# Attention over pairs of items: a turn's transposes, scores and V products in another order

## The chip, the cores and the metric

The kernel runs on one core of one Trainium2 chip. The metric is the device time in microseconds of one launch, lower is better. TensorE (PE) multiplies and transposes, VectorE (DVE), ScalarE (ACT) and GpSimd (POOL) do the rest, and each engine works through its own list of instructions in the order written; semaphores tie the lists together.

## What is computed

Two layers of a transformer block and then a third block, on 256 tokens of width 1024, all in float32. The change concerns the attention inside the first two layers. In the first layer these are 8 heads of attention on selected keys and 8 heads of causal attention; in the second, 16 heads with three branches, of which two (selected and window keys) go through the changed code and the third, on compressed keys, joins them:

```
s = jnp.where(mask, s, NEG_INF)
m = jnp.max(s, axis=-1, keepdims=True)
p = jnp.where(mask, jnp.exp(s - m), 0.0)
return p / jnp.maximum(jnp.sum(p, axis=-1, keepdims=True), TINY)
...
s_s = jnp.einsum('bqgjd,bgqmd->bgjqm', qrc, kg).astype(jnp.float32) * scale
p_s = masked_softmax(s_s, ...)
o_s = jnp.einsum('bgjqm,bgqmd->bqgjd', p_s.astype(vg.dtype), vg)
...
o = gc[..., 0:1] * o_c + gc[..., 1:2] * o_s + gc[..., 2:3] * o_w
```

## The kernel before

Every engine has its own program, written out by hand; no scheduler moves anything. Large products run through `product`: weights land by DMA in a ring of three tiles, ScalarE and VectorE split each into a high and a low part (`hi` L958, `lo` L1456, 2048 columns each), and TensorE multiplies three times (L2358 to L2360) into PSUM banks.

Between such products stand the two attention stages, `attention` in the programs of PE, DVE and ACT and `scale_probs` in POOL's. Their work is a list of *items*, 16 in the first layer and 32 in the second. An item has two branches of scores, 128 queries against 128 or 256 keys each. In the first layer an item is one head with both halves of the queries, 128 + 256 = 384 columns. In the second it is one head and one half of the queries with the two kinds of keys: 256 columns for the first half of the queries, 512 for the second, and pairs of the one and the other take turns.

The loop runs over t = 0, 2, 4, ...; one pass is called *turn t*. In it TensorE does four things for different pairs, so that the pairs overlap:

- the scores S of items t and t+1 (L2451), into one PSUM bank per item (bank 6 for even items, bank 7 for odd); they wait until VectorE has masked all earlier items;
- in the second layer, `between`: at turns 2 and 4 the transposes of the compressed branch's probabilities (L2716), which wait for VectorE (`compressed_prob`, L2041 to L2046);
- the transposes T(t-4) and T(t-3) of the probabilities (L2461), into bank 4 for even items and bank 5 for odd. They wait until GpSimd has scaled the item, and until the bank's last tenant, item t-6 or t-5, has been copied out (`turn_free`);
- the V products PV(t-6, t-5) (L2476; L2468 first adds the compressed branch), from the copies, into one of four banks of heads.

VectorE masks the scores (L1624; it also takes their maximum), `weighs` each item (the reciprocal of its sum, L1613, times its gate in the second layer, L1616), and copies the even items' transposes out of bank 4 (L1635). ScalarE takes the exponentials (L1025) and copies the odd items' transposes out of bank 5 (L1035). GpSimd multiplies the probabilities by the weight (L801). The buffer of a copy is free again when the V products of two items before are done, so copy(t-4) and copy(t-3) wait for PV(t-6, t-5). Scores, masked scores and transposes have two buffers each, probabilities four. When a bank of heads is complete (every 4 items in the first layer, 8 in the second), ScalarE rounds it (L1041) and VectorE subtracts (L1643): the *handover* of a bank to the next product.

Other work is hung into the turns. First layer: the search for best keys on VectorE at turns 4 and 6, half a weight tile at turns 8 and 16. Second layer: softmax of the compressed branch at turns 0 to 3, and one weight tile (ScalarE after turn 30, VectorE in turn 32).

Of the kernel before, what the change touches and what calls it, by code (L numbers as in the profile page):

```python
# [32 lines left out]
F32 = mybir.dt.float32  # L33
# [203 lines left out]
def build(nc, a, out):  # L237
    ctx = ExitStack()
    with ctx:
# [710 lines left out]
        def _(act):  # L950
# [62 lines left out]
            def attention(items, run, banks, apart=False, between=None):  # L1013

                n, per = run.n, run.per
                for t in range(0, n + 6, 2):
                    if t < n:
                        for i in (t, t + 1):
                            it, g = items[i], run.first + i
                            act.wait_ge(item_masked, g + 1)  # L1020
                            if i >= 4:
                                act.wait_ge(turned, run.batch + i - 3)
                            for m in range(2):
                                a_, b_ = it.at[m], it.at[m] + it.branches[m].nk
                                ins = act.activation(run.prob[g % 4][:, a_:b_], run.masked[g % 2][:, a_:b_], ACT.Exp, scale=-1.0,  # L1025
                                                     bias=item_min[:, 2 * i + m:2 * i + m + 1],
                                                     accum_out=item_sum[:, 2 * i + m:2 * i + m + 1])
                            ins.then_inc(exped, 1)
                    if 0 <= t - 4 < n:
# [5 lines left out]
                        act.activation(run.probt[1][:, 0:w], TB[(run.batch + i) % 2][:, 0:w], ACT.Copy).then_inc(turn_act, 1)  # L1035
                    if between:
                        between(t)
                    if t >= 6 and (t - 4) % per == 0:
                        k = banks[(t - 4) // per - 1]
                        act.wait_ge(pved, run.outs + t - 4)  # L1040
                        act.activation(ahi[:, bank_chunks(k, apart), :], G[k][:, :].rearrange("p (k t) -> p k t", k=2),  # L1041
                                       ACT.Copy).then_inc(heads_hi, 1)
# [407 lines left out]
        def _(dve):  # L1450
# [154 lines left out]
            def attention(items, run, banks, apart=False, between=None, ahead=None):  # L1605

                n, per = run.n, run.per
                for t in range(0, n + 6, 2):
                    for i in (t, t + 1):
                        if 2 <= i < n + 2:  # L1610
                            inv = item_inv[:, 2 * i - 4:2 * i - 2]
                            dve.wait_ge(exped, run.first + i - 1)
# [23 lines left out]
                    if between:  # L1636
                        between(t)
                        between(t + 1)
# [1338 lines left out]
```

## Time and profile before

| | us |
|---|---|
| median of 3 runs | 1389.55 |
| lowest, highest | 1386.38, 1393.16 |
| span of the profiled execution | 1388.2 |
| TensorE busy in it | 1303.7 |
| VectorE, ScalarE, GpSimd busy | 1001.5, 750.1, 183.6 |
| attention of the first layer | 129.3 to 162.9 of the span |
| attention of the second layer | 500.0 to 568.5 of the span |

For the profiled execution the page gives the span, from its first instruction to its last, and no other time. A row of a timeline has the start, the busy time, the engine, the line, output and inputs, shapes, and in brackets how long the engine sat idle before it and what ended that. Records of one engine overlap a little, so what an instruction costs its engine is the distance to the next start. The TensorE clock is given as a share of full speed, which is 2.4 GHz; 0.50 is 1.2 GHz. A matmul on float32 leaves two records.

### The profile page before, as it was taken

How to read it: one execution, taken by the hardware profiler on the slowest of the kernel's cores; microseconds unless marked ns; L12 is line 12 of the kernel's file. 1: busy time of each engine (PE TensorE's matmuls, PEld its weight loads, DVE VectorE, ACT ScalarE, POOL GpSimd, SP SyncE). 2: the span in 40 equal slices, each digit the busy share in tenths (PEclk: the TensorE clock that was granted, in tenths of full speed). 3: DMA queues.
4: the chain of work that ended last, by engine and by line, in shares of the span. 5: the costliest groups of instructions: out<-in, count | busy, mean ns of one | idle time of the engine just before them, and what ended most of it. 6: DMA issues, size and time to landing. Idle time of an engine off the chain costs nothing.

```text
span 1388.2 us, 18236 instructions
## 1 busy us (share of the span) xinstructions
PE 1303.7 (94%) x6687; PEld 1075.9 (78%) x6687; DVE 1001.5 (72%) x1526; ACT 750.1 (54%) x951; POOL 183.6 (13%) x325
## 2 busy tenths in 40 slices
PE   6998898999999988889999999999979999999996
PEld 5876577888887876777888878877768888888885
DVE  5877776655555776666655558878589898989896
ACT  5654645444444347455444445484447777767674
POOL 0641301000000425120000000240124000000000
PEclk9999999999999979999999999999989999999999
DMA  8552143655656310235655664545649898999890
GB/s 281 177 171 77 58 125 121 213 181 183 190 171 182 116 43 2 77 109 170 221 181 182 193 192 149 185 146 191 272 157 359 329 358 311 370 311 368 311 365 33
DMA packets 122934, 271.85 MB, mean 196 GB/s; under 512 B 15190, under 2 KB 68588, under 8 KB 108268
## 3 DMA queue, kind: packets, MB, share of 16 engines
q1 hardware_dynamic: 122728, 270.84, 57.2%
q8 instruction: 46, 0.75, 0.2%
q14 instruction: 28, 0.23, 0.1%
q10 hardware_dynamic: 132, 0.03, 0.0%
HBM read 269.80 MB, written 1.05 MB: 195 GB/s over the span
## 4 chain that ended last, share of the span: by engine, by line
PE 83%; DVE 9%; ACT 4%; issue 2%; POOL 1%; DMA 0%; SPq 0%; DVEq 0%; ACTq 0%
PE bank L2358 24%; PE bank L2360 24%; PE bank L2359 24%; DVE t_wlo L1456 2%; PE bank L2836 1%; ACT t_whi L958 1%; PE bank L2425 1%; PE bank L2461 1%; PE bank L2476 1%; PE bank L2434 1%; DVE t_z L1624 1%; PE bank L2509 1%; PE bank L2451 1%; PE bank L2542 1%; PE bank L2896 1%
## 5 line engine op out<-in xcount | busy, mean ns | idle before, releaser
L1456 DVE TENSOR_TENSOR t_wlo<-t_raw,t_whi 128x2048 fp32r<-128x2048 f32 (+2 forms) x143 | 316.6, 2227 | 124.0 <-ACT t_whi L958 122.9
L2358 PE MATMUL bank<-t_whi,t_ahi 128*128 128x512 f32 (+3 forms) x808 | 316.7, 392 | 12.4 <-DVE t_wlo L1456 3.9
L2358 PE MATMUL bank<-t_whi,t_bhi 128*128 128x512 f32 (+1 forms) x800 | 311.2, 389 | 4.4 <-issue 4.1
L2360 PE MATMUL bank<-t_whi,t_alo 128*128 128x512 f32 (+3 forms) x808 | 311.8, 386 | 0.0
L2359 PE MATMUL bank<-t_wlo,t_ahi 128*128 128x512 f32 (+3 forms) x808 | 311.8, 386 | 0.0
L958 ACT ACTIVATE t_whi<-t_raw 128x2048 fp32r<-128x2048 f32 (+3 forms) x144 | 263.8, 1843 | 80.2 <-PE bank L2360 76.5
L2360 PE MATMUL bank<-t_whi,t_blo 128*128 128x512 f32 (+1 forms) x800 | 305.3, 382 | 0.0
L2359 PE MATMUL bank<-t_wlo,t_bhi 128*128 128x512 f32 (+1 forms) x800 | 304.7, 381 | 0.0
L2358 PEld LDWEIGHTS bank<-t_whi,t_ahi 128*128 128x128 f32 x808 | 152.3, 188 | 47.5 <-issue 7.0
L2358 PEld LDWEIGHTS bank<-t_whi,t_bhi 128*128 128x128 f32 x800 | 150.5, 188 | 35.3 <-issue 6.8
L2360 PEld LDWEIGHTS bank<-t_whi,t_alo 128*128 128x128 f32 x808 | 152.2, 188 | 30.3
L2359 PEld LDWEIGHTS bank<-t_wlo,t_ahi 128*128 128x128 f32 x808 | 152.3, 189 | 28.7
L2360 PEld LDWEIGHTS bank<-t_whi,t_blo 128*128 128x128 f32 x800 | 150.3, 188 | 29.8
L2359 PEld LDWEIGHTS bank<-t_wlo,t_bhi 128*128 128x128 f32 x800 | 150.6, 188 | 27.3
L1486 DVE TENSOR_TENSOR t_wlo<-t_raw,t_whi 128x2048 fp32r<-128x2048 f32 x48 | 109.4, 2290 | 17.4 <-ACT t_whi L971 17.2
L971 ACT ACTIVATE t_whi<-t_raw 128x2048 fp32r<-128x2048 f32 x48 | 92.1, 1920 | 38.4 <-PE bank L2360 38.4
L1486 DVE TENSOR_TENSOR t_wlo<-t_memo,t_whi 128x2048 fp32r<-128x2048 f32 x33 | 75.5, 2291 | 14.6 <-ACT t_whi L971 14.4
L971 ACT ACTIVATE t_whi<-t_memo 128x2048 fp32r<-128x2048 f32 x34 | 65.1, 1918 | 26.3 <-PE bank L2360 26.3
L1486 DVE TENSOR_TENSOR t_wlo<-t_feat,t_whi 128x2048 fp32r<-128x2048 f32 x32 | 73.1, 2289 | 3.5 <-ACT t_whi L971 3.3
L971 ACT ACTIVATE t_whi<-t_feat 128x2048 fp32r<-128x2048 f32 x32 | 61.4, 1918 | 23.7 <-PE bank L2360 23.7
L1076 ACT ACTIVATE t_shared<-bank,t_half_scale 128x256 f32<-128x256 f32 x44 | 18.5, 470 | 72.4 <-PE bank L2360 69.2
L1080 ACT ACTIVATE t_ahi<-bank 128x512 fp32r<-128x512 f32 x22 | 13.2, 600 | 69.7 <-PE bank L2542 69.7
(422 smaller groups left out, 1404.1 us busy)
## 6 DMA issues: line engine op xcount, KB each, us to landing
t_raw<-in_ffn_w_in SPq DMA_DIRECT2D x88, 512.0 KB, 4.6
t_raw<-in_ffn_w_out SPq DMA_DIRECT2D x22, 1024.0 KB, 4.9
t_raw<-in_w_in SPq DMA_DIRECT2D x18, 1024.0 KB, 5.1
t_raw<-in_exp_w_up SPq DMA_DIRECT2D x18, 1024.0 KB, 6.9
t_raw<-in_exp_w_gate SPq DMA_DIRECT2D x15, 1024.0 KB, 7.3
t_raw<-in_exp_w_down SPq DMA_DIRECT2D x15, 1024.0 KB, 6.8
t_memo<-in_exp_w_down SPq DMA_DIRECT2D x14, 1024.0 KB, 7.1
t_feat<-in_exp_w_gate SPq DMA_DIRECT2D x12, 1024.0 KB, 6.4
```

The lines of the kernel that those rows point to most:

```text
L958: act.activation(whi[slot][:, 0:n], raw[slot][:, 0:n], ACT.Copy).then_inc(hi_done, 1)
L971: act.activation(whi[u % RING][:, :], RAW[slot], ACT.Copy).then_inc(hi_done, 1)
L1076: act.activation(silu[:, c, 0, :], up_bank(b, j, c)[:, 0:FB], ACT.Tanh, scale=half_scale[:, c:c + 1]).then_inc(ff_tanh, 1)
L1456: dve.tensor_tensor(wlo[slot][:, 0:n], raw[slot][:, 0:n], whi[slot][:, 0:n].bitcast(F32), ALU.subtract).then_inc(lo_done, 1)
L1486: dve.tensor_tensor(wlo[u % RING][:, :], RAW[plan.raw_slot(u)], whi[u % RING][:, :].bitcast(F32), ALU.subtract).then_inc(lo_done, 1)
L1624: ins = dve.tensor_tensor_reduce(run.masked[g % 2][:, s_], SCB[g % 2][:, s_], b_.bias, -it.scale, -TAKEN, ALU.add, ALU.min, item_min[:, 2 ...
L2358: pe.matmul(dst, lhi, rhi_, start=start, stop=False)
L2359: pe.matmul(dst, lhi, rlo_, start=False, stop=False)
L2360: return pe.matmul(dst, llo, rhi_, start=False, stop=stop)
L2425: ins = pe.transpose(bank[:, T * n + P * c:T * n + P * c + P], src(c, 2 * b + n), ident[:, :])
L2434: ins = pe.transpose(bank[:, T * n + P * c:T * n + P * c + P], jobs[2 * b + n](c), ident[:, :])
L2451: ins = pe.matmul(SCB[(run.first + i) % 2][:, it.at[m]:it.at[m] + b_.nk], b_.q, b_.k, start=True, stop=True)
```

## The change

It reorders the work of a turn on three engines and removes nothing. Numbers of operations and their sizes stay.

TensorE's turn becomes: T(t-4), S(t, t+1), `between`, PV(t-6, t-5), T(t-3). In turn 4 of the second layer `between` comes first of all. In ScalarE's turn the copy of item t-3 stands between the exponentials of items t and t+1. In VectorE's turn come both masks, the copy of item t-4, and then the weighing of items t-1 and t (before: of t-2 and t-1, ahead of the masks). Masks now wait by themselves for the exponentials that read their buffer. In the second layer the work hung into VectorE's turn comes ahead of the weighing, in the first behind it. The handover starts a turn later on ScalarE, at the head of its turn, and two turns later on VectorE, between the two masks.

```diff
@@ ACT
-                for t in range(0, n + 6, 2):
+                for t in range(0, n + 8, 2):
+                    if t >= 8 and (t - 6) % per == 0:
+                        k = banks[(t - 6) // per - 1]
+                        act.wait_ge(pved, run.outs + t - 6)
+                        act.activation(ahi[:, bank_chunks(k, apart), :], G[k][:, :].rearrange("p (k t) -> p k t", k=2),
+                                       ACT.Copy).then_inc(heads_hi, 1)
                     if t < n:
...
+                        exp_item(t)
                     if 0 <= t - 4 < n:
                         i = t - 3
                         act.wait_ge(turned, run.batch + i + 1)
...
+                    if t < n:
+                        exp_item(t + 1)
                     if between:
                         between(t)
...
@@ DVE
+                for t in range(0, n + 10, 2):
+                    if t < n:
+                        mask_item(t)
+                    if t >= 10 and (t - 8) % per == 0:
...
+                        dve.wait_ge(heads_hi, run.banks + bank_)
+                        dve.tensor_tensor(alo[:, bank_chunks(k, apart), :], G[k][:, :].rearrange("p (k t) -> p k t", k=2),
+                                          ahi[:, bank_chunks(k, apart), :].bitcast(F32), ALU.subtract).then_inc(heads_lo, 1)
+                    if t < n:
+                        mask_item(t + 1)
                     if ahead:
                         ahead(t)
                     if 0 <= t - 4 < n:
...
-                    if between:
+                    if between and apart:
                         between(t)
                         between(t + 1)
...
+                    for i in (t - 1, t):
+                        if 0 <= i < n:
+                            weigh_item(i)
+                    if between and not apart:
+                        between(t)
+                        between(t + 1)
...
@@ PE
                 for t in range(0, n + 6, 2):
+                    if between and t == 4:
+                        between(t)
+                    if 0 <= t - 4 < n:
+                        turn_item(t - 4)
                     if t < n:
...
-                    if between:
+                    if between and t != 4:
                         between(t)
-                    if 0 <= t - 4 < n:
-                        for i in (t - 4, t - 3):
-                            pe.wait_ge(prob_scaled, run.outs + i + 1)
...
                     if 0 <= t - 6 < n:
                         two = (t - 6, t - 5)
...
+                    if 0 <= t - 4 < n:
+                        turn_item(t - 3)
```

`mask_item` (DVE) is the old mask with one more wait, `exped` for the item two before; `weigh_item` and `exp_item` (ACT) are the old lines; `turn_item` (PE) is the old transposes of one item, with its two waits. Lines behind the change shift: S is L2486, T L2470, PV L2504 with L2496, the copy on VectorE L1657, weighing L1632 and L1635, the handover on VectorE L1645, a weight tile L1462.

TensorE, second layer, a short turn and the long one behind it. Banks 6 and 7 take scores, 4 and 5 transposes, 2 is a bank of heads. Before:

```order
L2451 MATMUL bank6<-t_feat 128x128
L2451 MATMUL bank7<-t_feat 128x128
L2451 MATMUL bank6<-t_z,t_feat 128x128
L2451 MATMUL bank7<-t_z,t_feat 128x128
L2461 MATMUL bank4<-t_ident,t_feat 128x128 x2
L2461 MATMUL bank5<-t_ident,t_feat 128x128 x2
L2468 MATMUL bank2<-t_shared,t_z 64x128 x2
L2476 MATMUL bank2<-t_shared,t_z 64x128 x8
L2451 MATMUL bank6<-t_feat 128x256
L2451 MATMUL bank7<-t_feat 128x256
```

And now:

```order
L2470 MATMUL bank4<-t_ident,t_feat 128x128 x2
L2486 MATMUL bank6<-t_feat 128x128
L2486 MATMUL bank7<-t_feat 128x128
L2486 MATMUL bank6<-t_z,t_feat 128x128
L2486 MATMUL bank7<-t_z,t_feat 128x128
L2496 MATMUL bank2<-t_shared,t_z 64x128 x2
L2504 MATMUL bank2<-t_shared,t_z 64x128 x8
L2470 MATMUL bank5<-t_ident,t_feat 128x128 x2
L2470 MATMUL bank4<-t_ident,t_feat 128x128 x4
L2486 MATMUL bank6<-t_feat 128x256
```

The transposes into bank 4 moved ahead of the scores, those into bank 5 behind the V products.

TensorE, second layer, turns 2 to 4; the rows that read `t_ident,t_z` are the compressed branch's transposes. Before:

```order
L2716 MATMUL bank<-t_ident,t_z 128x128 x4
L2451 MATMUL bank<-t_feat 128x128 x2
L2451 MATMUL bank<-t_z,t_feat 128x128 x2
L2716 MATMUL bank<-t_ident,t_z 128x128 x4
L2461 MATMUL bank<-t_ident,t_feat 128x128 x4
```

And now:

```order
L2746 MATMUL bank<-t_ident,t_z 128x128 x8
L2470 MATMUL bank<-t_ident,t_feat 128x128 x2
L2486 MATMUL bank<-t_feat 128x128 x2
L2486 MATMUL bank<-t_z,t_feat 128x128 x2
L2470 MATMUL bank<-t_ident,t_feat 128x128 x6
```

Both compressed transposes and T(0) stand ahead of the scores of items 4 and 5.

VectorE, second layer, from the copy of item 26 to the end. Before:

```order
L1635 COPY t_shared<-bank4 128x512
L1613 RECIPROCAL t_item_inv<-t_item_sum 128x2
L1616 TENSOR_TENSOR t_item_inv<-t_item_inv,t_z 128x2
L1613 RECIPROCAL t_item_inv<-t_item_sum 128x2
L1616 TENSOR_TENSOR t_item_inv<-t_item_inv,t_z 128x2
L1635 COPY t_shared<-bank4 128x256
L1456 TENSOR_TENSOR t_wlo1<-t_raw1,t_whi1 128x2048
L1635 COPY t_shared<-bank4 128x512
```

And now:

```order
L1657 COPY t_shared<-bank4 128x512
L1632 RECIPROCAL t_item_inv<-t_item_sum 128x2
L1635 TENSOR_TENSOR t_item_inv<-t_item_inv,t_z 128x2
L1632 RECIPROCAL t_item_inv<-t_item_sum 128x2
L1635 TENSOR_TENSOR t_item_inv<-t_item_inv,t_z 128x2
L1645 TENSOR_TENSOR t_alo<-bank0,t_ahi 128x2x256
L1657 COPY t_shared<-bank4 128x256
L1462 TENSOR_TENSOR t_wlo1<-t_raw1,t_whi1 128x2048
L1632 RECIPROCAL t_item_inv<-t_item_sum 128x2
L1635 TENSOR_TENSOR t_item_inv<-t_item_inv,t_z 128x2
```

The weighing of item 31, the last, now stands behind the weight tile, and a handover came in from an earlier turn.

## Rows read from the trace of the kernel before

**Rows 1.** The page, busy time, share and instructions by engine.
```profile
PE 1303.7 (94%) x6687; PEld 1075.9 (78%) x6687; DVE 1001.5 (72%) x1526; ACT 750.1 (54%) x951; POOL 183.6 (13%) x325
```

**Rows 2.** Stretches: length, busy PE, PEld, DVE, ACT, POOL; clock, DMA share, GB/s.
```profile
129.30:162.90 33.60, 23.05 (x211) 15.33 (x209) 25.09 (x110) 23.24 (x78) 16.16 (x32) 0.95 0.09 31
500.00:568.50 68.50, 56.41 (x501) 42.01 (x500) 45.40 (x228) 42.42 (x153) 30.78 (x64) 0.84 0.03 12
510.00:515.00 5.00, 4.07 (x16) 2.61 (x16) 3.01 (x17) 2.10 (x10) 3.09 (x6) 0.50 0.00 0
...
518.45:553.97 35.52, 30.89 (x335) 22.98 (x333) 24.93 (x145) 25.68 (x101) 21.36 (x44) 1.00 0.01 2
```

**Rows 3.** TensorE's timeline, second layer, a long turn and a short one.
```profile
521.26 0.70 PE L2451 MATMUL bank<-t_feat 64*128 64x256 f32 x4
...
522.32 1.09 PE L2461 MATMUL bank<-t_ident,t_feat 128*128 128x128 f32 x8
...
524.21 0.49 PE L2451 MATMUL bank<-t_feat 64*128 64x128 f32 x4
...
525.15 0.41 PE L2461 MATMUL bank<-t_ident,t_feat 128*128 128x128 f32 x2 [0.23 <-DVE t_shared L1635]
525.89 0.41 PE L2461 MATMUL bank<-t_ident,t_feat 128*128 128x128 f32 x2 [0.33 <-issue]
...
527.48 0.70 PE L2451 MATMUL bank<-t_feat 64*128 64x256 f32 x4
```

**Rows 4.** VectorE's timeline beside them: masks, copies, weighing, handover.
```profile
522.42 0.42 DVE L1624 CUSTOM_DVE_ANT_0 t_z<-bank,t_causal 128x256 f32<-128x256 f32 x1 [0.30 <-PE bank L2451]
...
523.11 0.16 DVE L1613 RECIPROCAL t_item_inv<-t_item_sum 128x2 f32<-128x2 f32 x1
...
524.32 0.69 DVE L1635 COPY t_shared<-bank 128x512 f32<-128x512 f32 x1 [0.16 <-PE bank L2476]
524.93 0.15 DVE L1613 RECIPROCAL t_item_inv<-t_item_sum 128x2 f32<-128x2 f32 x1
...
525.19 0.28 DVE L1624 CUSTOM_DVE_ANT_0 t_z<-bank,t_causal 128x128 f32<-128x128 f32 x1
...
525.61 0.16 DVE L1613 RECIPROCAL t_item_inv<-t_item_sum 128x2 f32<-128x2 f32 x1
...
527.65 0.42 DVE L1635 COPY t_shared<-bank 128x256 f32<-128x256 f32 x1 [1.24 <-PE bank L2476]
528.58 0.69 DVE L1643 TENSOR_TENSOR t_alo<-bank,t_ahi 128x512 fp32r<-128x512 f32 x1 [0.51 <-ACT t_ahi L1041]
```

**Rows 5.** TensorE's timeline, the scores behind a handover.
```profile
531.25 0.49 PE L2451 MATMUL bank<-t_feat 64*128 64x128 f32 x4 [0.81 <-DVE t_item_min L1624]
```

**Rows 6.** Second layer, turn 4: TensorE's scores of items 4 and 5; VectorE's first mask.
```profile
508.50 0.80 PE L2451 MATMUL bank<-t_feat 64*128 64x128 f32 x4 [1.25 <-DVE t_item_min L1624]
...
510.51 0.28 DVE L1624 CUSTOM_DVE_ANT_0 t_z<-bank,t_causal 128x128 f32<-128x128 f32 x1
```

**Rows 7.** Second layer, the end: T(28) on TensorE, the weight tile on VectorE and ScalarE.
```profile
558.43 0.41 PE L2461 MATMUL bank<-t_ident,t_feat 128*128 128x128 f32 x2 [1.50 <-DVE t_shared L1635]
...
562.67 2.28 DVE L1456 TENSOR_TENSOR t_wlo<-t_raw,t_whi 128x2048 fp32r<-128x2048 f32 x1
...
559.22 1.90 ACT L958 ACTIVATE t_whi<-t_raw 128x2048 fp32r<-128x2048 f32 x1
```

**Rows 8.** First layer: TensorE's timeline from turn 12; then two stretches with the clock.
```profile
148.85 1.48 PE L2451 MATMUL bank<-t_feat 64*128 64x128 f32 x8 [0.17 <-DVE t_item_min L1624]
...
151.86 0.93 PE L2451 MATMUL bank<-t_feat 64*128 64x128 f32 x8
...
156.33 0.52 PE L2461 MATMUL bank<-t_ident,t_z 128*128 128x128 f32 x3 [1.63 <-DVE t_feat L1635]
...
143.30:146.50 3.20, 1.47 (x14) 0.91 (x13) 3.17 (x13) 2.78 (x11) 1.90 (x4) 1.00 0.00 0
146.50:148.00 1.50, 1.50 (x11) 1.17 (x13) 1.23 (x6) 0.34 (x1) 0.29 (x1) 0.54 0.01 5
```

More of the change, by code:

```diff
@@ L1035, in attention @@
                         act.activation(run.probt[1][:, 0:w], TB[(run.batch + i) % 2][:, 0:w], ACT.Copy).then_inc(turn_act, 1)
+                    if t < n:
+                        exp_item(t + 1)
                     if between:
                         between(t)
[L1038 to L1042, printed above, removed]
             def mem_attention(run, banks, first_out):
@@ new lines, in mask_item @@
+                def mask_item(i):
+                    it, g = items[i], run.first + i
+                    dve.wait_ge(scored, g + 1)
+                    if i >= 2:
+                        dve.wait_ge(exped, g - 1)
+                    for m, b_ in enumerate(it.branches):
+                        s_ = slice(it.at[m], it.at[m] + b_.nk)
+                        ins = dve.tensor_tensor_reduce(run.masked[g % 2][:, s_], SCB[g % 2][:, s_], b_.bias, -it.scale,
+                                                       -TAKEN, ALU.add, ALU.min, item_min[:, 2 * i + m:2 * i + m + 1])
+                    ins.then_inc(item_masked, 1)
@@ L2441, in attention, with turn_item @@
                 n = run.n
+                def turn_item(i):
+                    pe.wait_ge(prob_scaled, run.outs + i + 1)
+                    bank = turn_free(run.batch + i)
+                    for b in range(items[i].width // P):
+                        ins = pe.transpose(bank[:, P * b:P * b + P], run.prob[(run.first + i) % 4][:, P * b:P * b + P], ident[:, :])
+                    ins.then_inc(turned, 1)
                 for t in range(0, n + 6, 2):
+                    if between and t == 4:
+                        between(t)
+                    if 0 <= t - 4 < n:
+                        turn_item(t - 4)
                     if t < n:
@@ L2453, in attention @@
                                     ins.then_inc(scored, 1)
-                    if between:
+                    if between and t != 4:
                         between(t)
-                    if 0 <= t - 4 < n:
-                        for i in (t - 4, t - 3):
-                            pe.wait_ge(prob_scaled, run.outs + i + 1)
-                            bank = turn_free(run.batch + i)
-                            for b in range(items[i].width // P):
-                                ins = pe.transpose(bank[:, P * b:P * b + P], run.prob[(run.first + i) % 4][:, P * b:P * b + P], ident[:, :])
-                            ins.then_inc(turned, 1)
                     if 0 <= t - 6 < n:
```

56 lines of the change are left out of this document (21 added, 35 removed).

## The prediction

> **What bounds the kernel now.** I read the page's shares first: TensorE is busy 94% of the span [rows 1]. The change touches two stages only, in which TensorE is not full: the first layer's attention, 129.3 to 162.9, and the second layer's, 500.0 to 568.5, with 23.05 of 33.60 us and 56.41 of 68.50 us of matmul time [rows 2]. No other engine is full there either, so both are bound by chains between engines, and the timelines of the engines must be laid side by side.
>
> Names: S is a turn's scores, T(i) one item's transposes, PV a turn's V products, copy(i) the copy of T(i)'s bank. In the second layer turns alternate. A *short turn* (two items of 256 columns) has S 0.71 us (524.21 to 525.15, less 0.23 idle), T 0.41, and T with the PV of the long items before it 1.59 (525.89 to 527.48), so PV 1.18; a *long turn* has S 1.06 (521.26 to 522.32), T of two items 1.09, so about 0.54 each, and T and PV together 1.89 (to 524.21) [rows 3]. On VectorE a long item's mask takes 0.69 (522.42 to 523.11), a short one's 0.42 (525.19 to 525.61), a copy 0.69 or 0.42, one item's weigh 0.26 (524.93 to 525.19) [rows 4]. Between engines: S ends 522.32, mask starts 522.42, so 0.10; copy ends 525.01, T starts 525.15, so 0.14; PV ends 527.48, copy starts 527.65, so 0.17 [rows 3, 4].
>
> Now TensorE runs almost without a gap: a short and a long turn take 6.22 us (521.26 to 527.48) [rows 3]. Where a bank of heads is handed over, VectorE waits 0.51 for ScalarE's half, then subtracts for 0.69 ahead of the masks [rows 4], and the next short turn's S waits 0.81 [rows 5]. From 518.45 to 553.97, eleven turns, the sum is 35.52 us with 30.89 busy [rows 2].
>
> **The change, part by part.**
>
> *Scores behind the first transposes (the main term).* T(t-4) may start only when copy(t-6), the same bank's last tenant, is done on VectorE. That copy stands behind both masks of its turn. Before, S went out ahead of T(t-4) and needed only the masks. Now S waits for the copy too, and the next masks wait for S. This closes a ring: S, masks or PV, copy, T, next S.
> - Short turn: S 0.71 + PV 1.18 + 0.17 + copy 0.42 + 0.14 + T of a long item 0.54 = 3.16. (The masks, 0.10 + 2 x 0.42, are done earlier than PV.)
> - Long turn: S 1.06 + 0.10 + two masks 1.38 + copy 0.69 + 0.14 + T of a short item 0.41 = 3.78. (PV is done earlier here.)
>
> A pair takes 6.94 in place of 6.22. The second transposes, T(t-3), lie behind PV while VectorE copies: no cost. ScalarE's copy(t-3) then starts after them and is done within its 0.4 to 0.6, ahead of the next PV, which stands behind T and S (0.41 + 0.71 at least). Weighing now comes after the copy, 0.52 for two items, inside VectorE's wait for S; its order was no bound and GpSimd has a turn of slack.
>
> *The bank's handover.* The split moves between two masks of a turn two later, where ScalarE's half is long done. The 0.51 wait and the 0.81 of TensorE vanish; the 0.61 that the subtraction holds VectorE moves the masks' end to 0.71 + 0.10 + 0.84 + 0.61 = 2.26, against the copy's other condition, PV's end at 0.71 + 1.18 + 0.17 = 2.06: 0.2 later, two times in this stretch.
>
> Sum for the eleven turns: 5 pairs x 6.94 + 3.16 + 2 x 0.2 = 38.26, against 35.52: **+2.7 us**. A bound from below: without the ring TensorE's own work would be the floor, a short turn 0.71 + 2 x 0.41 + 1.18 = 2.71, a long one 2.95 (521.26 to 524.21), 5.66 a pair, 31.0 in all, -4.5.
>
> *The second layer's start.* Turn 4's first work is now the compressed branch's second transpose, which waits for VectorE's probabilities; before, S(4) went out ahead of it, at 508.50, and mask 4 began at 510.51, straight after the probabilities and one weigh [rows 6]. VectorE has one weigh of 0.26 less ahead of those probabilities, so they end near 510.1. Then transpose 0.9, T(0) 0.55, S(4) 1.2 at the half clock that this stretch has (0.50, [rows 2]): S(4) ends at 512.8, and mask 4 begins 2.3 later than it did. Masks, copies and T(1) follow from it in the same order, so the first steady short turn begins near 520.7 in place of 518.45: **+2.3 us**. Nothing hides it. Its bounds: 0 if the later masks catch up in the slack of turn 6, 3.1 (508.50 to 511.6) if none is made good.
>
> *The second layer's end.* Before, T(28) waits 1.50 for a copy [rows 7]; now T(28), PV(26, 27) and T(29) follow almost at once (-3). But weigh(31) now stands behind the splitting of a weight tile, 2.28 us [rows 7], which itself waits for ScalarE's 1.90 [rows 7], and T(31) and the last PV wait for weigh(31) and GpSimd's scaling. ScalarE began its tile 5.25 after the last S (553.97 to 559.22, [rows 2, 7]); without the handover's delay of the masks, some 0.8, that is 4.5. Then its tile until 6.4, VectorE's until 8.6, weigh and scaling (I estimate 0.3 and 1.3) until 10.3, T 0.5 to 1.0, ScalarE's copy 0.7, last PV 1.2 to 2.4: 12.9 at full clock, 14.5 at half, against 14.5 now (553.97 to 568.5, [rows 2]). I take 13.6: **-0.9 us**, ends -1.6 and 0.
>
> *The first layer.* All its items have 384 columns. In turns 4 to 10 VectorE works without a pause on masks, a search for best keys and half a weight tile; that work is unchanged, its only new waits (weigh(t) for the exponential of the same turn) some 0.1 a turn, and the start of turn 12 stays. In turns 12 and 14 the ring shows. S (0.93) and T (0.52) [rows 8] are 0.86 and 0.41 without the overlap of the records; mask and copy, midway between those of 256 and 512 columns, are 0.56 each: S 0.86 + 0.10 + masks 1.12 + copy 0.56 + 0.14 + T 0.41 = 3.19, plus 0.61 for the split in turn 12. Before, those turns took 3.01 (148.85 to 151.86) and 4.47 (151.86 to 156.33, of it 1.63 waiting for a copy that stood behind the handover) [rows 8]: 7.48 in all against 6.99 now. The tail from T(12) was 6.5 (156.33 to the stage's end at 162.85, [rows 2, 8]); now T(12), PV, T(13) fill VectorE's 2.6 us of split, half tile and copy, then T 0.41, PV about 0.8, T 0.41, ScalarE's copy 0.7, PV 0.8: 5.8. Gain 0.5 + 0.7, and 0.1 of turn 12's start: 1.3. Against it stands TensorE's clock. It was granted 2.4 GHz up to 146.5 and fell to 1.2 GHz (0.54) then, after a stretch in which TensorE was busy 1.47 of 3.20 us [rows 8]; that stretch will be as thin again, and with the ring the slow T, S and PV now delay VectorE, by 0.7. **-0.6 us**, ends -1.3 and +3 (slow through to 160).
>
> The Trainium skill ("TensorE: Matmul & The Clock Gate", "Part 1: The HAM clock gate") puts the half rate down to idleness and says that activity releases it. Taken so, this stage, whose longest idle time of TensorE is 1.63, would not fall at all and this term would be -1.3; the row with 0.54 speaks against that reading, so I keep the loss.
>
> Total: +2.7 + 2.3 - 0.9 - 0.6 = +3.5 us. The profiled span is 1388.2, 1.35 below the median 1389.55 of the three times; the difference is applied to the median: **1393.0 us**.
>
> **The rivals.**
> *No ring: TensorE is the bound* (0.2). If VectorE's copy is over before TensorE asks, the pairs go to 5.66: -4.5 + 2.3 - 0.9 - 0.6 = -3.7, 1385.9. For it: TensorE was gapless at 6.22, and T(t-3) now covers the copy in part. Against it: the masks of a long turn alone leave the copy unfinished until 3.4 after S starts, when TensorE's work ends at 2.4.
> *The clock falls in the second layer's steady turns* (0.08): TensorE then takes double for S, PV, T in the ring, 0.71 + 1.18 + 0.54 + 1.06 + 0.41 = 3.9 more a pair, 5.5 pairs: +21, 1414. For it: TensorE works 5.66 of 6.94 us, 82%, against 87% now (30.89 of 35.52) with the clock at 1.00 [rows 2]. Against it: the pairs behind a handover were as thin as this, and the clock stayed. It decides from the first fall on, since slow work in the ring is late work.
> *Thin stretches at the ends* (0.17): the clock rises later in the second layer's start or falls once more in the first layer's: +3 to +6 on the sum, 1396 to 1399.
> *The ring half hidden* (0.1), a pair at 6.3: 5 x 6.3 + 3.0 = 34.5, -1.0 + 2.3 - 0.9 - 0.6 = -0.2: 1389.4.
>
> **How the numbers follow.** My forecast, +2 to +5, has 0.45; the rivals as above. A measurement of this kernel can tell about 0.5%, 7 us. Faster than 1382.6 needs more than the whole no-ring case: 0.04. Slower than 1396.5: the clock case and most of the thin stretches: 0.2. Within: 0.76. The range from 1385.0 to 1400.0 leaves out the clock case and a little below the no-ring case.
>
> **What would show it.** In the second layer: long turns with T(t-4) waiting 0.9 for VectorE's copy, short ones 0.4; S never waiting for a mask; pairs of 6.9; S(4) near 511.6; a gap of 2 to 3 us ahead of T(31); the next product near 572.3. In the first: it near 162.2. Pairs at 5.6 to 6.2 would show the ring wrong; a clock of 0.50 after turn 8 the clock case.

## The result, and the profile after

| | before | after |
|---|---|---|
| median | 1387.73 us (1383.79 to 1393.16) | 1394.36 us (1392.40 to 1397.83) |
| span of the profiled execution | 1388.2 us | 1394.3 us |

The ratio is 1.0047, with a 95% interval of 1.0038 to 1.0057: the changed kernel is slower by 6.5 us (5.3 to 7.9). The more runs of before have a median 1.8 us under that of the first three, so the forecast of 1393.0 lies close to the measured time partly by luck: the forecast *difference* of +3.5 is only about half of the measured one.

TensorE's busy time hardly moved, against [rows 1]:

```profile
PE 1305.2 (94%) x6687; PEld 1076.3 (77%) x6687; DVE 1005.7 (72%) x1526; ACT 750.5 (54%) x951; POOL 181.7 (13%) x325
```

The two attention stages and the second one's eleven steady turns, with the columns of [rows 2]:

```profile
129.71:162.94 33.23, 22.96 (x209) 15.15 (x208) 24.45 (x109) 23.41 (x78) 17.18 (x32) 0.95 0.09 29
499.91:572.27 72.36, 54.97 (x499) 39.78 (x498) 50.15 (x228) 42.74 (x153) 30.42 (x64) 0.88 0.05 16
520.44:558.41 37.97, 31.63 (x335) 22.99 (x334) 28.39 (x146) 26.50 (x104) 21.10 (x45) 1.00 0.01 2
```

From first scores to next product, the first stage took 33.25 before and takes 33.23 now; the second took 68.27 and takes 72.36. In the steady turns TensorE does the same work in 37.97 in place of 35.52. Of those 2.45, 1.71 are idle time (6.34 against 4.63) and 0.74 busy time, although the work is the same; for the 0.74 I have no cause. Where the idle time lies now stands in the brackets of TensorE's timeline, the counterpart of [rows 3] and [rows 5]:

```profile
529.97 0.63 PE L2470 MATMUL bank<-t_ident,t_feat 128*128 128x128 f32 x4 [0.30 <-DVE t_shared L1657]
530.53 0.70 PE L2486 MATMUL bank<-t_feat 64*128 64x256 f32 x4
...
533.91 0.41 PE L2470 MATMUL bank<-t_ident,t_feat 128*128 128x128 f32 x2 [0.85 <-DVE t_shared L1657]
...
537.01 0.63 PE L2470 MATMUL bank<-t_ident,t_feat 128*128 128x128 f32 x4 [0.43 <-ACT t_shared L1044]
```

T(t-4) is now the first work of each turn, and each time it waits for VectorE's copy: 0.85 where a short turn begins, 0.30 where a long one does. (The prediction counts the first of them as the end of the long turn's ring, and the second as that of the short turn's.) Scores wait for nothing of their own. At 537.01 the handover's subtraction has gone through VectorE one turn earlier, and the wait is 0.13 longer than the usual 0.30. The bracket names ScalarE's copy, because that was the last to end by the profile; but in the program T(t-4) does not wait for that copy, which is of item t-5. VectorE's copy(t-6) ends at 536.86, 0.15 ahead of it, and that is the usual distance.

The second stage's start and end, on TensorE, and the weight tile with the last weighing on VectorE, against [rows 6] and [rows 7]:

```profile
509.84 1.11 PE L2746 MATMUL bank<-t_ident,t_z 128*128 128x128 f32 x4 [2.92 <-DVE t_z L2068]
...
511.31 0.80 PE L2486 MATMUL bank<-t_feat 64*128 64x128 f32 x4
...
568.66 0.66 PE L2470 MATMUL bank<-t_ident,t_feat 128*128 128x128 f32 x4 [2.71 <-POOL t_feat L801]
```

```profile
564.78 2.29 DVE L1462 TENSOR_TENSOR t_wlo<-t_raw,t_whi 128x2048 fp32r<-128x2048 f32 x1 [0.81 <-ACT t_whi L958]
566.99 0.16 DVE L1632 RECIPROCAL t_item_inv<-t_item_sum 128x2 f32<-128x2 f32 x1
```

TensorE stands idle for 2.92 ahead of the compressed branch's transposes, and S(4) starts at 511.31. T(31) waits 2.71, since its weighing stands behind the tile. The product begins at 572.27, 3.77 later than before. From there to the end of the profiled execution another 2.3 are lost although nothing was changed there; the last two experiments are about those.

### The profile page after: what moved, and what is told of

It reads as the page before. It is cut to its first block, busy times and chain, and to the rows that moved or that the text cites. A ratio compares the mean times of both kernels' runs of the same rounds, so it can differ in the third digit from the quotient of the medians.

```text
span 1394.3 us, 18278 instructions
## 1 busy us (share of the span) xinstructions
PE 1305.2 (94%) x6687; PEld 1076.3 (77%) x6687; DVE 1005.7 (72%) x1526; ACT 750.5 (54%) x951; POOL 181.7 (13%) x325
## 4 chain that ended last, share of the span: by engine, by line
PE 84%; DVE 9%; ACT 3%; issue 2%; POOL 1%; DMA 0%; SPq 0%; DVEq 0%; ACTq 0%; POOLq 0%
PE bank L2380 24%; PE bank L2382 24%; PE bank L2381 24%; DVE t_wlo L1462 2%; PE bank L2866 1%; PE bank L2486 1%; ACT t_whi L958 1%; PE bank L2447 1%; PE bank L2470 1%; PE bank L2456 1%; DVE t_z L1624 1%; PE bank L2504 1%; PE bank L2539 1%; PE bank L2572 1%; PE bank L2926 1%
## 5 line engine op out<-in xcount | busy, mean ns | idle before, releaser
L1462 DVE TENSOR_TENSOR t_wlo<-t_raw,t_whi 128x2048 fp32r<-128x2048 f32 (+2 forms) x143 | 316.6, 2226 | 125.0 <-ACT t_whi L958 123.9
L1492 DVE TENSOR_TENSOR t_wlo<-t_memo,t_whi 128x2048 fp32r<-128x2048 f32 x33 | 75.4, 2287 | 14.6 <-ACT t_whi L971 14.4
```

Source lines behind the costliest of these rows:

```text
L1462: dve.tensor_tensor(wlo[slot][:, 0:n], raw[slot][:, 0:n], whi[slot][:, 0:n].bitcast(F32), ALU.subtract).then_inc(lo_done, 1)
L1492: dve.tensor_tensor(wlo[u % RING][:, :], RAW[plan.raw_slot(u)], whi[u % RING][:, :].bitcast(F32), ALU.subtract).then_inc(lo_done, 1)
```

## Experiments

Times are medians; "before" is always the kernel before on the same chip. Experiments 5, 6, 7, 9 and 10 have one run each, and the runs of before alone spread over 1383 to 1394; so these five argue by the stages in their profiles, and not by their total times. "Eleven turns" is the time from S(8) to S(30) of the second layer: 35.52 before, 37.97 after.

**1. The new order in the first layer alone, and 2. in the second alone.** Each `attention` is there in the old and the new form; the layers' calls choose.

```diff
-                    attention(items1(), s["heads"], between=compressed)
+                    attention1(items1(), s["heads"], between=compressed)
```

> Only the first layer's attention has the new order on all three engines; the second layer's has the old. In the profile of the changed kernel the first layer's stage ended 0.1 us later than before, so by my account (the loss sits in the second layer) this kernel takes what the kernel before takes, -0.5 to +0.8 us. If the other 2.3 us of the loss of 6.6, which the trace shows only late in the third block, came from the first layer in some lasting way, it would take +2 to +3 us. If the ring of scores, masks, copy and transposes were not there, this stage would have gained 2 us.

> Only the second layer's attention has the new order. By my account its stage is 4.1 us longer (about 2.3 at turn 4, 2.4 to 2.7 in eleven steady turns, 0.7 less at the end), so the product behind it starts near 572.2 in place of 568.5 and the kernel takes +4 us. If the late 2.3 us follow from the shift of everything behind, +6 to +6.5. If the loss is spread over both layers, under +3.

With the new order in the first layer the time was 1384.55 against 1388.78, ratio 0.9978 (0.9963 to 0.9994). Its stage took 33.30, 0.05 from before's, and the second 68.22. With the new order in the second layer the time was 1393.93, ratio 1.0040 (1.0025 to 1.0056); the stage took 72.38, as in the changed kernel, and the first 33.25. So the loss is the second layer's. The 3.0 us that the first kernel is faster by were not expected (-0.5 to +0.8 was). They show in no stage of its profile, which was taken of an execution of 1389.74, its slowest but one; I have no cause for them.

**3. Scores first again.** Of the changed kernel, T(t-4) goes back behind the scores; T(t-3) stays behind PV, and all else stays.

```diff
-                    if 0 <= t - 4 < n:
-                        turn_item(t - 4)
                     if t < n:
                         g = run.first + t
...
+                    if 0 <= t - 4 < n:
+                        turn_item(t - 4)
                     if between and t != 4:
```

> The changed kernel with one step undone on TensorE: the scores of a turn stand ahead of the transposes T(t-4) again, in both layers (T(t-3) stays behind the V products, and all of ScalarE's and VectorE's order stays; in turn 4 of the second layer the compressed branch's transpose still comes first). Ring theory: the scores no longer wait for VectorE's copy, a pair of steady turns of the second layer falls from 6.9 to TensorE's own 5.6 to 5.7, the eleven turns from 38 to 31; total 5 to 8 us below the changed kernel, so 0 to 2 us below the kernel before. If the pairs stay at 6.9, VectorE's or ScalarE's new order is what lengthens them, not TensorE's, and the total stays within 1 us of the changed kernel.

1385.16, ratio 0.9973 (0.9961 to 0.9986): faster than before. Its eleven turns:

```profile
516.11:547.08 30.97, 30.97 (x334) 22.78 (x333) 28.38 (x146) 26.23 (x101) 20.88 (x44) 1.00 0.01 3
```

TensorE is busy for the whole of them. All the waits went with that one block of code, and the first stage fell to 31.43, the second to 64.57, together 9.6 less than in the changed kernel, where 5 to 8 in all were expected. The ring is shown, and its price is 7.0 us in these turns, not 2.5: the rest of the change gains what hides the difference.

**4. The handover alone.** On the kernel before, the split of a bank moves as in the change; every other order is the old one.

```diff
@@ DVE
-                    if t >= 6 and (t - 4) % per == 0:
-                        bank_ = (t - 4) // per
...
                     for i in (t, t + 1):
+                        if i % 2 and t >= 10 and (t - 8) % per == 0:
+                            bank_ = (t - 8) // per
```

> The kernel before with one part of the change alone: ScalarE rounds a finished bank of heads at the head of the next turn, VectorE subtracts between the two masks of the turn behind that. Theory: the wait of 0.5 on VectorE and of 0.8 on TensorE behind each handover go, in the first layer 1.6 at one handover: second layer's steady turns 35.5 to 34, first layer's stage 1 us shorter, total -2 to -3 us. If the wait is only put off (the subtraction between the masks holds up the scores as it did ahead of them), within 0.5 us of the kernel before.

1382.65, ratio 0.9961 (0.9949 to 0.9973). The eleven turns take 33.90, 1.62 less, which is twice the 0.81 of [rows 5]; the stages 30.66 and 63.13. In all it is 5.4 us faster, where 2 to 3 were expected. The second stage's end gained most, 11.0 from the last S to the product in place of 14.53. That stretch in this kernel, with T(28) in it, and then the same in the kernel before:

```profile
547.72:558.73 11.01, 8.14 (x95) 6.25 (x93) 7.76 (x22) 6.21 (x14) 4.09 (x9) 1.00 0.08 12
...
551.62 0.41 PE L2461 MATMUL bank<-t_ident,t_feat 128*128 128x128 f32 x2 [0.94 <-DVE t_shared L1641]
```

```profile
553.97:568.50 14.53, 10.85 (x94) 8.40 (x92) 7.47 (x22) 6.21 (x14) 4.06 (x9) 0.77 0.14 50
```

T(28) waits 0.94 where before it waited 1.50 [rows 7], and the clock stayed at 2.4 GHz. TensorE's busy time falls by 2.7 (10.85 to 8.14) for the same work, so in these two profiles most of the 3.5 is the clock. This profile is of the fastest of the ten runs, 1378.58 against the median of 1382.65; that the handover keeps the clock up there in every run is not shown.

**5. Turn 4 of the second layer with its scores first,** the rest of the changed kernel kept.

```diff
-                    if between and t == 4:
-                        between(t)
-                    if 0 <= t - 4 < n:
+                    if 0 < t - 4 < n:
                         turn_item(t - 4)
...
-                    if between and t != 4:
+                    if between:
                         between(t)
+                    if t == 4:
+                        turn_item(t - 4)
```

> The changed kernel with turn 4 alone put back on TensorE: scores of items 4 and 5 first, then the compressed branch's second transpose, then T(0). All other turns keep the new order. Theory: in the second layer S(4) begins 8.3 us after S(0) as before (11.4 in the changed kernel) and S(8) 18.2 to 18.6 (20.5), the stage falls from 72.4 to about 70.1 us. If the loss at the start came from VectorE's order (weighing behind the compressed branch), S(8) stays near 20.5.

1393.11 in one run. S(4) came 8.04 after the stage's start (after: 11.40, before: 8.27), but S(8) at 18.73 (20.53 and 18.22). TensorE:

```profile
509.98 1.11 PE L2746 MATMUL bank<-t_ident,t_z 128*128 128x128 f32 x4 [0.93 <-DVE t_z L2068]
512.28 1.54 PE L2470 MATMUL bank<-t_ident,t_feat 128*128 128x128 f32 x6 [0.76 <-POOL t_feat L801]
```

Of the 2.31 us that the start lost, 1.8 come back. The other 0.5 is not taken apart: T(1) now waits 0.76 for GpSimd, whose scaling of item 1 waits for a weighing behind the compressed probabilities, and T(2), at 1.2 GHz, stands ahead of S(6). The stage took 71.09, 1.27 less than after's, where 2.3 were expected; at its end T(31) ran at 1.2 GHz here (1.12, against 0.66 in the changed kernel).

**6. The last weighing ahead of the weight tile,** the rest of the changed kernel kept.

```diff
-                    if between and apart:
+                    if between and apart and t < n:
...
-                    if between and not apart:
+                    if between and not (apart and t < n):
```

> The changed kernel with one step moved on VectorE: in the second layer, once no scores are left (turn 32), the weighing of item 31 comes ahead of the weight tile and not behind it. Theory: the idle time of 2.7 us ahead of T(31) goes to under 0.5, the last V products then wait for the copy of item 30, now behind the tile; from the last scores to the product 10.5 to 11 us in place of 13.8, the stage 69.3 in place of 72.4. If the last stretch is set by ScalarE's tile instead, 13 us or more remain.

1392.33 in one run, the stage 71.94: a miss. TensorE at its end:

```profile
566.07 1.11 PE L2470 MATMUL bank<-t_ident,t_feat 128*128 128x128 f32 x4 [1.66 <-POOL t_feat L801]
567.87 0.69 PE L2496 MATMUL bank<-t_shared,t_z 128*64 128x128 f32 x4 [0.69 <-ACT t_shared L1044]
```

T(31) waits 1.66, not 2.71. The weighing did come early, but GpSimd's two scalings of item 31, here and then in the changed kernel, were not equally long:

```profile
562.78 3.23 POOL L801 TENSOR_TENSOR t_feat<-t_feat,t_item_inv 128x256 f32<-128x256 f32 x2 [0.42 <-DVE t_item_inv L1635]
```

```profile
567.42 1.18 POOL L801 TENSOR_TENSOR t_feat<-t_feat,t_item_inv 128x256 f32<-128x256 f32 x2 [3.52 <-DVE t_item_inv L1635]
```

One of the two takes 2.66 here, where the others take 0.62. It runs while VectorE splits the weight tile (563.25 to 565.54), which the changed kernel's do not. In experiment 8, where the tile starts at 552.11 and the scaling ends at 552.73, the scaling keeps its 1.19 and VectorE takes 2.76 for the tile in place of 2.29. So the two engines' work side by side costs one or the other time in these two profiles; GpSimd's times are rough. And what came forward ran slower on TensorE: the four transposes take 1.11 at 1.2 GHz, against 0.66 in the changed kernel. Only 0.4 is left.

**7. The ring alone.** On the kernel before, T(t-4) ahead of the scores from turn 6 on, with no other edit.

```diff
                 for t in range(0, n + 6, 2):
+                    if 0 < t - 4 < n:
+                        turn_item(t - 4)
                     if t < n:
...
-                        for i in (t - 4, t - 3):
...
+                        if t == 4:
+                            turn_item(t - 4)
+                        turn_item(t - 3)
```

> The kernel before with one step of the change alone: on TensorE T(t-4) stands ahead of the scores from turn 6 on; T(t-3), VectorE and ScalarE as before. Ring theory: here the V products stand behind T(t-3) too, and one weighing lies between the masks, so a short turn takes 0.71 + 0.41 + 1.18 + 0.17 + 0.42 + 0.14 + 0.54 = 3.6 and a long one 1.06 + 0.10 + 1.38 + 0.26 + 0.69 + 0.14 + 0.41 = 4.0, a pair 7.6 in place of 6.2; the eleven turns 42 to 44 in place of 35.5, each first transpose waiting for VectorE's copy. If the ring needs ScalarE's or VectorE's new order, the pairs stay at 6.2 to 7.0.

1398.50 in one run. The eleven turns take 41.27, 5.75 more than before, the first stage 37.02, 3.8 more. Some of the 3.8 is the clock, 0.86 in that stage against 0.95 [rows 2]. A steady pair takes 7.55, where 7.6 was expected. TensorE:

```profile
530.27 0.41 PE L2446 MATMUL bank<-t_ident,t_feat 128*128 128x128 f32 x2 [1.12 <-DVE t_shared L1635]
...
533.61 0.63 PE L2446 MATMUL bank<-t_ident,t_feat 128*128 128x128 f32 x4 [0.67 <-DVE t_shared L1635]
```

The waits are longer than in the changed kernel (0.85 and 0.30), as the expectation's sums have it: VectorE still weighs ahead of its masks here, and T(t-3) stands ahead of PV. Alone on the old order this step thus costs 5.75, and on top of the change's other steps 7.0.

**8. The mended version:** experiment 3, with turn 4 as in 5 and the weighing as in 6.

> The changed kernel with three steps undone: scores ahead of T(t-4) in every turn, turn 4 as before, and item 31 weighed ahead of the weight tile. T(t-3) stays behind the V products, the handover and VectorE's and ScalarE's new order stay. Sum of the single effects in the second layer: pairs at 5.65, start as before, 3 us less at the end: stage 58.5 to 59.5 us against 68.3 before and 72.4 changed; first layer 31.4. Total 10 to 12 us under the kernel before (1377 to 1379). If the effects overlap (one wait hides behind the next), 6 to 8 us under it.

1383.68, ratio 0.9960 (0.9945 to 0.9976), 5.6 us faster than before: about as good as the handover alone, and less than expected. The stages of its profile (an execution of 1378.13) take 31.37 and 60.12. The eleven turns are gapless as in 3:

```profile
514.59:545.55 30.96, 30.96 (x333) 22.78 (x332) 28.36 (x146) 26.24 (x101) 20.90 (x44) 1.00 0.01 3
...
555.62 0.44 PE L2494 MATMUL bank<-t_shared,t_z 128*64 128x128 f32 x4 [1.76 <-DVE t_shared L1657]
```

The last PV waits 1.76 for a copy that stands behind the weight tile. Two of its runs took 1378 and four 1384 us. The second stage is 8.15 shorter than before's, the first 1.9; the median gives back 4 to 5 of those 10, and no profile of a 1384 us run was taken, so where is open.

**9 and 10. The copy done twice,** in the second layer of the changed kernel and of the kernel before.

```diff
+                        if apart:
+                            step(dve.tensor_copy(run.probt[0][:, 0:w], TB[(run.batch + i) % 2][:, 0:w]))
                         dve.tensor_copy(run.probt[0][:, 0:w], TB[(run.batch + i) % 2][:, 0:w]).then_inc(turn_dve, 1)
```

> The changed kernel with VectorE's copy of the even items' transposes done twice in the second layer (one more 0.42 or 0.69 us each; output unchanged). Ring theory: the copy is a link of every turn's ring, so each pair of turns grows by its two copies, 0.42 + 0.69 plus two hand-backs of the repeated copy, some 1.1 to 1.3; the eleven steady turns go from 37.97 to 43.9 to 45, the waits of T(t-4) for VectorE's copy from 0.85 and 0.30 to 1.5 and 0.8, and the second stage from 72.4 to 80 to 82 us. Rival (the longer turns came from the clock or from TensorE's own order, not from waiting for the copy): the waits grow by less than half of the added copy and the stage stays under 76.

> The kernel before with the same copy done twice. Ring theory: without the ring the copy has some slack here, about 1.1 of VectorE's waiting in each pair; a pair grows by less than the copies add, 0.2 to 0.8 in place of 1.1 to 1.3; the eleven steady turns go from 35.5 to between 36.5 and 40, the second stage from 68.3 to between 70 and 74. Rival (VectorE's copy bounds both orders alike): the growth is the same as in the changed kernel, 6 us or more over the eleven turns.

In the new order: 1408.13 in one run against 1388.9 of before, some 14 us above the changed kernel, and its stage took 82.49 (80 to 82 expected). In the old: 1391.06 in one run, 2 us above before, which is within the spread of before's runs; the eleven turns below carry the comparison. TensorE in the new order, two starts of turns, then the V products of the turn from 540.09, and two stretches:

```profile
531.66 0.41 PE L2472 MATMUL bank<-t_ident,t_feat 128*128 128x128 f32 x2 [1.58 <-DVE t_shared L1659]
...
535.09 0.63 PE L2472 MATMUL bank<-t_ident,t_feat 128*128 128x128 f32 x4 [0.76 <-DVE t_shared L1659]
...
541.00 1.83 PE L2506 MATMUL bank<-t_shared,t_z 128*64 128x128 f32 x16
...
540.09:548.00 7.91, 7.41 (x53) 5.42 (x54) 4.48 (x21) 2.22 (x11) 3.66 (x8) 0.57 0.01 2
532.00:540.09 8.09, 5.75 (x62) 4.16 (x61) 6.14 (x29) 5.07 (x20) 3.81 (x9) 1.00 0.00 0
```

A pair takes 8.09 for 6.90, 1.19 more, which is the two copies, 1.11, and their hand-backs. In the old order the eleven turns went only from 35.52 to 37.38. Its stage took 68.81, under the 70 expected, because the part ahead of S(8) took 17.07 in place of 18.22: the clock was back at 2.4 GHz by the V products of turn 6 (0.44 and 0.61, against 0.70 and 1.07 before). The eleven turns of the new order took 46.62, more than 5 x 8.09 and a short turn: at 541 the clock fell to 1.2 GHz, after a pair in which TensorE was busy 5.75 of 8.09, and the next pair took 10.27, where another one with a handover took 8.44. This is the rival of the falling clock: it came here, cost 1.8 and was over after one pair. The pair from 523.91 to 532.00 has the same length and the same waits and kept the full clock, and so did the pairs behind the fall.

**11 and 12. A pause.** The kernel before in its old order, with VectorE subtracting a half weight tile 3 or 5 times more at the second layer's end. The results are overwritten by the real tile.

```diff
                         if t == 32:
+                            u = at[0]
+                            dve.wait_ge(hi_done, u + 1)
+                            for _ in range(3):
+                                step(dve.tensor_tensor(wlo[u % RING][:, 0:1024], raw[u % RING][:, 0:1024],
+                                                       whi[u % RING][:, 0:1024].bitcast(F32), ALU.subtract))
                             split_to(s["vg"][-1].end + 1)
```

> The kernel before, with nothing of its order changed; VectorE subtracts a half weight tile three times more ahead of its tile at the second layer's end (about 1.15 us each, 3.4 in all; the result is overwritten by the real tile). VectorE had 1.47 us to spare behind the tile, so the second layer's stage ends about 2.0 us later. If the time followed the stages alone, the total would be +2.0. Theory (where TensorE's clock falls later in the kernel depends on when each stretch is reached): the total differs from the stage's delay by 1 us or more, either way, with the low stretches behind 620 us at other places than before.

> The same with five more half tiles, 5.75 us, so the stage ends about 4.3 us later, about as much as the changed kernel's (4.1 in its profile). If the time followed the stages alone, the total would be +4.3. Theory: the total comes out away from that, as the changed kernel's +6.6 does from its +4.1; if it is near +6.5, with a low stretch at 964 to 970, the delay's length alone explains the changed kernel's extra 2; near +4.3 with no such stretch, the excess belongs to something else of the changed kernel.

Three: 1393.93, ratio 1.0044 (1.0024 to 1.0063), some 6 us slower (3.3 to 8.8) though the product starts only 1.99 later, 1.41 of it in the second stage. Five: 1395.43, ratio 1.0043 (1.0027 to 1.0060), also 6 us (3.7 to 8.3), with the product 5.30 later (its stage took 74.00, 1.4 over the expectation, the PV behind the pause at 1.2 GHz). With five the time agrees with the stage, against my expectation; with three it does not. The same instruction behind the same idle time, in the kernel before, after, with three and with five:

```profile
960.78 0.50 PE L2358 MATMUL bank<-t_whi,t_ahi 128*128 128x512 f32 x1 [2.00 <-DVE t_wlo L1456]
```

```profile
964.64 0.50 PE L2380 MATMUL bank<-t_whi,t_ahi 128*128 128x512 f32 x1 [2.00 <-DVE t_wlo L1462]
```

```profile
962.67 0.50 PE L2363 MATMUL bank<-t_whi,t_ahi 128*128 128x512 f32 x1 [2.01 <-DVE t_wlo L1456]
```

```profile
966.84 0.50 PE L2363 MATMUL bank<-t_whi,t_ahi 128*128 128x512 f32 x1 [2.02 <-DVE t_wlo L1456]
```

And 5 us of work from 1.2 or 1.3 behind each, in the same order (the third number from the end is the clock, the x behind PE's busy time counts its matmuls):

```profile
962.00:967.00 5.00, 5.00 (x23) 4.11 (x23) 4.86 (x3) 0.00 (x0) 0.00 (x0) 1.00 0.66 174
```

```profile
965.90:970.90 5.00, 5.00 (x16) 3.98 (x15) 4.42 (x2) 0.00 (x0) 0.00 (x0) 0.66 0.53 168
```

```profile
964.00:969.00 5.00, 5.00 (x17) 3.97 (x16) 4.34 (x2) 0.00 (x0) 0.00 (x0) 0.68 0.68 144
```

```profile
968.10:973.10 5.00, 5.00 (x24) 4.13 (x23) 4.90 (x3) 0.00 (x0) 0.00 (x0) 1.00 0.65 155
```

Shifted by 1.89 or 3.86, TensorE falls to 1.2 GHz there and does 16 or 17 matmuls in place of 23 or 24; shifted by 0 or 6.06, it does not. The next wait of TensorE comes at 982.71, 986.19, 988.19 and 988.74 (before, three, after, five): the changed kernel and the pause of three lose 1.6 between the two places, the pause of five nothing. The changed order is not needed for this loss; each of the four is one profiled execution.

## Why the prediction held, point by point

- **The ring: right in mechanism and size.** Predicted +2.7 for the eleven turns, measured +2.45; pairs of 6.94 against 6.90, waits of 0.9 and 0.4 against 0.85 and 0.30. The experiments are steps on the way from 35.52 to 37.97: - 1.62 (handover, experiment 4) = 33.90; - 2.93 for the other orders together (T(t-3) behind PV, weighing behind the copy; from 4 to 3) = 30.97; + 7.00 for T(t-4) ahead of the scores. The sizes hold for this order of steps; taken first, the last one costs 5.75 (experiment 7). The floor of 31.0 that I named as the bound from below was what experiment 3 reached.
- **The handover: right.** The 0.81 vanished twice. What its subtraction costs in the ring I put at 0.2 each; it was 0.13.
- **The second layer's start: right.** +2.3 predicted, S(8) at +2.31; mask 4, predicted 2.3 later, began 12.66 after the stage's start (512.57) against 10.28, 2.38 later; S(4) "near 511.6" came at 511.31. Nothing hid it, as said.
- **The second layer's end: right.** -0.9 predicted, -0.67 measured (14.53 to 13.86). From the last S, at 558.41, VectorE's tile began after 6.37 (6.4 predicted) and ended after 8.6 (8.6), T(31) came after 10.25 (10.3), with a gap of 2.71 ahead of it, and PV took 2.27 (570.00 to 572.27), near the upper end of my 1.2 to 2.4. (The terms of that sum add up to 12.7 and 14.4, not 12.9 and 14.5.) What I did not see is that the handover alone could gain 3.5 here (experiment 4), 2.7 of it by the clock.
- **The first layer: mis-sized.** -0.6 predicted, -0.02 measured. I had the gain at 1.3 and the clock's cost at 0.7. The clock fell where I said, and about all of the gain was lost at that place. TensorE's clock in the two stretches, and its waits in the tail:

```profile
144.00:146.50 2.50, 0.85 (x9) 0.71 (x11) 2.50 (x12) 2.02 (x9) 0.84 (x1) 1.00 0.00 0
146.50:151.00 4.50, 4.50 (x32) 2.83 (x30) 2.21 (x12) 3.08 (x12) 3.71 (x8) 0.62 0.01 2
```

```profile
156.79 0.52 PE L2470 MATMUL bank<-t_ident,t_z 128*128 128x128 f32 x3 [0.56 <-DVE t_feat L1657]
...
159.72 0.55 PE L2470 MATMUL bank<-t_ident,t_z 128*128 128x128 f32 x3 [1.13 <-POOL t_z L801]
```

  S(12) came 20.45 after the stage's start where before it came at 19.25, 1.2 later. The start of S alone does not show where that was lost, since T(t-4) now stands ahead of it: S(10) was 1.24 late already (16.39 against 15.15). VectorE's masks show it. Those of turn 10 began 0.56 earlier than before (17.39 against 17.95 after the stage's start), those of turn 12 0.68 later (21.44 against 20.76). In between lie the V products (1.55) and transposes at 1.2 GHz for which copy(6) and T(8) wait, so with the ring slow work was late masks; how much of the 1.2 the ring alone would have taken at full clock no run separates. I had held "the start of turn 12 stays". From S(12) to T(12) it took 6.63 in place of 7.48, a gain of 0.85 and not 0.5: the 6.99 of the prediction counts T(12) itself, the 7.48 beside it does not. The tail took 6.15, where 5.8 was predicted. There I had left out that T(14) waits for GpSimd, 1.13. The reading of the Trainium skill ("TensorE: Matmul & The Clock Gate", "Part 1: The HAM clock gate") that was weighed there, half rate only after idleness and so no fall, has this row against it too: the longest idle time of TensorE ahead of the fall was 1.86.
- **Everything outside the stages: the step that failed.** I took the difference of the stages for the difference of the kernel. By the product's start the changed kernel was 3.77 behind, which is the forecast +3.5 nearly to the mark; the profiled execution then lost 0.1 up to 960, 1.6 between 960 and 988, and 0.6 behind that, 6.1 in all. I had looked for clock losses in the changed stages alone, under the rival of thin stretches at the ends, +3 to +6. That rival's size was about right and its place was wrong: the low stretch lay 390 us behind the change.
- **The rivals.** "No ring" fell by the waits. "The ring half hidden" fell by 6.90. The falling clock in the steady turns did not come: 1.00 with TensorE busy 31.63 of 37.97. It came in experiment 9, behind a pair with 5.75 of 8.09, and there it cost 1.8 and not 21, because the clock rose again; my price had it low to the end.

What stays open: the profile of one execution gives +6.1 and its explanation; that the 17 runs of each kernel differ by 6.5 for the same reason is argued and not shown. For it: three other kernels' medians stand as far from their stages (experiment 11: +2.0 at the product's start and +6 in all; experiment 8: -10 and -5.6; experiment 1: 0 and -3.0). In experiment 12 they agree (+5.3 and +6).

## What to carry to other kernels

On an engine that works in order, put ahead of a new item's first step nothing that waits for the previous items: here 0.9 us of transposes a pair, moved ahead of the scores, made every engine wait for the next round of the loop, and the price (7.0 us in eleven turns) was hidden by two good edits made with it. Take a change of several orders apart before judging it: the handover alone is faster than before by 0.4%, the whole change with the scores first by 0.3%, while the change as it stood is slower by 0.5%. And where the sum of stages is a few us of 1400, read the granted clock over the whole trace, not in the changed stages alone.

## What the runs showed of the hardware

Where TensorE falls to 1.2 GHz is not settled by the program. Experiments 11 and 12 have the same code up to the pause at 561 us, and their first attention stages differ by 2 us. TensorE's scores in the one and the other, each behind the same waits:

```profile
132.52 0.93 PE L2456 MATMUL bank<-t_feat 64*128 64x128 f32 x8 [1.28 <-DVE t_item_min L1624]
135.08 1.66 PE L2456 MATMUL bank<-t_feat 64*128 64x128 f32 x8 [1.63 <-DVE t_item_min L1624]
...
130.31:165.43 35.12, 26.40 (x209) 18.23 (x208) 24.89 (x109) 23.37 (x78) 16.20 (x32) 0.81 0.09 29
```

```profile
131.65 0.93 PE L2456 MATMUL bank<-t_feat 64*128 64x128 f32 x8 [1.28 <-DVE t_item_min L1624]
134.20 0.93 PE L2456 MATMUL bank<-t_feat 64*128 64x128 f32 x8 [1.63 <-DVE t_item_min L1624]
...
129.44:162.61 33.17, 22.78 (x210) 15.40 (x209) 24.79 (x109) 23.24 (x78) 16.17 (x32) 0.95 0.09 31
```

After idle times of 1.28 and 1.63 in both, the second scores take 1.66 in one execution and 0.93 in the other; one has it low here and not around 210 us, the other the reverse, so that the second stage begins within 1.0 us of the same time (500.81 and 499.80). The profile of before was of the second kind. A stage's time from one profile thus has 2 us of chance in it here, more than the 0.6 I had forecast for it; the first stages of experiments 3, 4, 7 and 8 are to be read with that in mind, while the eleven steady turns ran at 0.99 or 1.00 in every profile but that of experiment 9.

The Trainium skill ("TensorE: Matmul & The Clock Gate", "Part 1: The HAM clock gate") says that the block that watches TensorE's activity runs freely and does not start anew with a kernel, and that the transition therefore varies from run to run. The two stages above agree with it, and so do the four places around 964, where the same 2.0 us of idle time is followed by either level.
